# Own projections at seven fixed places of each steady tile

**Trace summary.** One profiled execution on the slowest core, in us unless ns is written; L12 is line 12 of the kernel. 1 busy time (PEld: TensorE's weight loads), 2 busy tenths in 40 slices (PEclk: granted clock), 3 DMA queues, 4 the chain that ended last, 5 costly groups with the idle time before them and its releaser, 6 DMA issues.

```text
span 729.0 us, 18579 instructions; the slowest of 8 cores (701.1 to 729.0 us)
## 1 busy us (share of the span) xinstructions
PE 617.3 (85%) x7710; PEld 568.5 (78%) x7710; DVE 429.5 (59%) x1186; ACT 248.1 (34%) x537; POOL 267.1 (37%) x388
## 2 busy tenths in 40 slices
PE   2899948899898982689899979989999989898794
PEld 1889947798787872679788878888888878787694
DVE  2938896776868501145667683666668855623323
ACT  4913112031312100435444525626354428222202
POOL 6603149393858402047434242333333533000000
PEclk9999979799999955899999998999999979869688
DMA  8926242133322216854622311313131230303232
GB/s 237 181 67 157 75 88 45 35 92 80 63 49 63 49 34 163 220 177 120 150 61 93 113 40 34 120 34 119 23 130 39 85 116 3 112 7 116 96 111 100
DMA packets 60676, 67.35 MB, mean 92 GB/s; under 512 B 30808, under 2 KB 45016, under 8 KB 60592
## 3 DMA queue, kind: packets, MB, share of 16 engines
q1 hardware_dynamic: 55920, 65.85, 32.5%
q10 hardware_dynamic: 4672, 0.31, 0.4%
HBM read 56.61 MB, written 8.13 MB: 89 GB/s over the span
## 4 chain that ended last, share of the span: by engine, by line
PE 40%; DVE 9%; ACT 7%; DMA 3%; issue 2%; SPq 1%; DVEq 0%; ACTq 0%
PE bank L1962 14%; PE bank L1956 11%; PE bank L1952 3%; PE bank L2052 3%; PE bank L2185 2%; DMA y_raw<-s_y_chunks 2%; DMA own_w<-in_w_in 2%; PE bank L2028 2%; PE bank L2138 2%; PE bank L2122 1%; PE bank L2044 1%; PE bank L1970 1%; ACT L1516 1%; ACT neg_z L1446 1%; ACT sg L1495 1%
## 5 line engine op out<-in xcount | busy, mean ns | idle before, releaser
L1956 PE MATMUL bank<-h_ext,own_w 128*128 128x136 f32 (+1 forms) x704 | 115.2, 313 | 26.1 <-DMA own_w<-in_w_in 18.5
L1956 PEld LDWEIGHTS bank<-h_ext,own_w 128*128 128x128 f32 x704 | 99.3, 208 | 33.8 <-DMA own_w<-in_w_in 17.2
L339 PE MATMUL proj_ps<-h_hi,w_high 128*128 128x384 f32 (+1 forms) x312 | 109.8, 352 | 0.8 <-PEq L195 0.8
L340 PE MATMUL proj_ps<-h_lo,w_high 128*128 128x384 f32 (+1 forms) x312 | 105.0, 336 | 0.0
L341 PE MATMUL proj_ps<-h_hi,w_low 128*128 128x384 f32 (+1 forms) x312 | 104.7, 336 | 0.0
L1402 POOL TENSOR_TENSOR ab_levels<-ab_t,level_masks 128x512 f32<-128x512 f32 x33 | 48.1, 1484 | 69.6 <-DVE ab_t L1754 69.6
L339 PEld LDWEIGHTS proj_ps<-h_hi,w_high 128*128 128x128 f32 x312 | 63.6, 204 | 3.4 <-issue 2.1
L340 PEld LDWEIGHTS proj_ps<-h_lo,w_high 128*128 128x128 f32 x312 | 63.7, 204 | 0.0
L341 PEld LDWEIGHTS proj_ps<-h_hi,w_low 128*128 128x128 f32 x312 | 63.4, 203 | 0.0
L1791 DVE TENSOR_TENSOR t_t<-t_t,bank 128x256 f32<-128x256 f32 (+1 forms) x84 | 33.7, 408 | 48.1 <-PE bank L1962 47.6
L1962 PE MATMUL bank<-t_t,x_m 64*64 64x64 f32 x1312 | 55.5, 226 | 2.8 <-ACT x_m L1446 2.4
(11 more groups left out here) (332 smaller groups left out, 1253.5 us busy)
## 6 DMA issues: line engine op xcount, KB each, us to landing
own_w<-in_w_in SPq DMA_DIRECT2D x10, 2048.0 KB, 11.8
w_raw<-in_w_in SPq DMA_DIRECT2D x13, 512.0 KB, 6.0
own_w<-in_w_up SPq DMA_DIRECT2D x3, 2048.0 KB, 13.2
projected<-proj_out SPq DMA_DIRECT2D x9, 516.5 KB, 4.2
raw<-projected SPq DMA_DIRECT2D x8, 580.5 KB, 6.8
xt<-in_x_window SPq DMA_DIRECT2D x8, 512.0 KB, 6.9
s_u_chunks<-proj_out SPq DMA_DIRECT2D x4, 516.0 KB, 4.8
s_u<-s_u_chunks SPq DMA_DIRECT2D x32, 64.5 KB, 3.7
```

Of the source, the lines that this page charges most:

```text
L339: pe.matmul(out, whi, xhi, start=first, stop=False)
L340: pe.matmul(out, whi, xlo, start=False, stop=False)
L1956: mm = mm_(region(n, EXT - first), wv[:, m, k], e.h_ext[:, k, first:EXT], **ends)
```

**Starting point.**

| | before |
|---|---|
| time, median of 3 runs | 732.7 us (724.7 to 734.65) |
| time of the profiled execution | 730.79 us |
| its span, slowest core (all cores) | 729.0 us (701.1 to 729.0) |
| PE busy (TensorE products) | 617.3 us, 85% |
| PEld busy (weight loads) | 568.5 us, 78% |
| DVE busy (VectorE) | 429.5 us, 59% |
| ACT busy (ScalarE) | 248.1 us, 34% |
| POOL busy (GpSimd) | 267.1 us, 37% |
| PE busy in 344 to 400 us, granted clock | 53.32 of 56 us, 1.00 |
| PE busy in 400 to 456 us, granted clock | 51.17 of 56 us, 0.94 |
| PE busy in 512 to 568 us, granted clock | 54.38 of 56 us, 1.00 |
| PE busy in 568 to 624 us, granted clock | 50.40 of 56 us, 0.91 |

**Reference program.**

```python
h = rmsnorm(x, g_pre)
s5_x, s5_z, rw_p, rw_z, pl_x, pl_z, gate_cols = jnp.split(h @ w_in, IN_SPLITS, axis=-1)
...
def step(s, inp):                       # RWKV-7, one position after the other
    r_t, w_t, k_t, v_t, kk_t, a_t = inp
    sa = jnp.einsum('bhvk,bhk->bhv', s, -kk_t)
    s = s * w_t[:, :, None, :] + sa[..., None] * (kk_t * a_t)[:, :, None, :] + v_t[..., None] * k_t[:, :, None, :]
    return s, jnp.einsum('bhvk,bhk->bhv', s, r_t)
...
merged = gates[:, :, 0] * u_s5 + gates[:, :, 1] * u_rw + gates[:, :, 2] * u_pl
out = merged @ w_o
return x + rmsnorm(out, g_post), ...
```

**Patch.**

`RUN` becomes 6 and holds only for the slots ahead of the first and behind the eighth tile. In the eight slots between, own products are dealt at seven places alone: behind the second `XT` of each of the five levels, and behind `w` and `tw` of the second chunk. Each place takes an equal part of the slot's share; the four of `clump` are counted in at the first place.

```diff
-RUN = 3
+RUN = 6
+HOLES = {("XT", 0, 1), ("XT", 1, 1), ("XT", 2, 1), ("XT", 3, 1), ("XT", 4, 1), ("w", 1), ("tw", 1)}
...
             due = min(round(first + share * so_far / total), len(parts))
-            if due - done >= RUN:
+            holes = [x for x in steps if (x[0], *x[2:]) in HOLES]
+            if 0 <= i < N - 1:
+                if s in holes:
+                    deal(min(round(first + share * (holes.index(s) + 1) / len(holes)), len(parts)))
+            elif due - done >= RUN:
                 deal(due)
```

**Effect.** New time over old: 1.0314, so slower.

| | before | changed |
|---|---|---|
| time, median of 7 runs | 732.7 us (724.7 to 735.67) | 761.8 us (748.44 to 784.39) |
| ratio to the kernel before | 1 | 1.0314, 95% interval 1.0243 to 1.0385 |

The change made the kernel slower by 3.1%, some 23 us. Five of the seven runs of the changed kernel, the profiled one among them, fell in a state in which one half of the chip has a lower clock, so the ratio rests on the other two (752.6 and 756.54 us), and what is read from its trace here comes from cores 0 to 3, the other half. The profiled execution took 748.44 us, the shortest of the seven; that is 17.65 us more than the profiled one of the kernel before.

A forecast was written before the change was run, and what follows sets the result against it. The prediction held that TensorE sets the pace in the steady tiles, so its standing, low clock and changes between kinds of product count. Terms -5 - 8 + 10 = -3 us took 732.7 to about 729 us, range 717 to 746.

The forecast's parts named there:

- the head loses its cover: At a steady tile's head, TensorE stands still about 1.3 us until the masked product is handed over; eight tiles, about 10 us added.
- I add nothing there: Later waits of a level, for VectorE's addition and transposition, lie under four or five products behind the second product; nothing added.
- fewer runs give back 5 us: In eight steady tiles, three or four fewer runs of own products, each really costing 0.15 to 0.2 us, save about 5 us.
- 8 us back from the waits for a bank: At steady tiles' heads, waits for VectorE to empty banks, about 7 us, plus 3 us of lower clock; 8 of 10 return.
- The rival that was named: The new 1.3 us stop drops TensorE's clock in each tile, some 2.5 us a tile, giving about 750 us; slower by over 2%: 0.19.

**Why the prediction was wrong.**

**What happened, and the main cause.** The change was forecast to leave the time about where it was (729 us, 717 to 746) and made it 3.1% slower (ratio 1.0314, 1.0243 to 1.0385). The main cause is that own products were taken from stretches in which TensorE has nothing else to do while a chain of another engine, mostly VectorE's, runs, and laid where they cover little. Three stretches lost their cover: a tile's head (in the seven steady slots measured on one core, waits for the masked product `ab_t` of 7.5 us instead of 0.5), a tile's end (waits for the features, `bC`, of 6.0 us instead of 2.0), and, by way of `RUN = 6`, the slot ahead of the steady ones (5.3 us of standing instead of 0.8). With those three covered again and the seven places kept, the ratio was 0.9996 (0.9936 to 1.0055). The runs at the seven places were shorter there, 3 or 4 own products instead of 4 to 9, so how much shorter runs did of it is not shown, and the steady slots still took 267.8 us where the kernel before had 263.35. Alone, in the kernel before, a bare head cost 1.0136 (1.0056 to 1.0216) and a bare end 1.0069 (1.0021 to 1.0116); with `RUN` at 3 in the slots around the steady ones, the changed kernel was at 1.0256 instead of 1.0314, a difference inside the noise. These parts, 1.4, 0.7 and 0.6%, make most of the 3.1%; the intervals are too wide to say whether a rest remains.

On the slowest core of the two profiles the loss lies in the seven steady slots, 285.2 us instead of 263.5: 12.55 us more of standing and, as a consequence of the stops, 9.15 more of busy time at a granted clock of 0.90 instead of 0.96. On the median core the standing grew as much (17.9 to 30.0 us) and makes up the whole growth of 11.65 us.

**Step: the head loses its cover, 1.3 us in each tile, about 10 us.** Right in place and size for the standing. In the seven steady slots measured on one core the waits for `ab_t` rose from 0.5 to 7.5 us, and one more stop of 1.2 us at the same place has no releaser in the profile; together that is about 1.2 a tile. The step left out the two tiles that also need the products with `rho`: there TensorE waited 3.7 us for `rb_t` in each. In slot 7, where both kernels have this wait, it was 1.9 us before.

**Step: "I add nothing there" for the later waits of a level.** Here the prediction failed first. It looked at the waits inside a level, those for VectorE's addition and transposition, which did stay small, put nothing on them, and gave no term to the end of the tile. The stretch from the spread of the norms to the next tile's first products lasts 6.9 us in either kernel, as the next tile's products wait there for VectorE's features (536.74 to 543.61 us before, 385.91 to 392.79 after). Before, 5 to 7 own products stood in it; the seven places leave 4, and the waits for `bC` rose from 2.0 to 6.0 us in seven tiles. With 0 or 1 left there, in the kernel before, they were 13.0 us.

**Step: the slots around the steady ones were given no term.** The diff's first line, `RUN = 6`, acts only there. In the slot ahead of the steady ones TensorE stood 5.3 us instead of 0.8, and the slot took 41.8 us instead of 38.05; with `RUN` back at 3 it took 38.15. Of its waits the longest, 2.3 us for `gate`, is one for a bank that ScalarE empties; three more (`t_m`, `x_m` and `ak_t`, 0.7 to 1.5 us each on the cores where they show) are stretches that the longer runs left bare.

**Step: fewer runs give back 5 us.** The prediction took three or four runs of own products fewer in a tile to be worth 0.15 to 0.2 us each. Not seen. In one tile at full clock (core 2, 508.79 to 543.61 us before, 510.48 to 547.12 after, 34 own products in each) the listed waits are 0.24 + 0.54 + 0.23 = 1.01 us before and 1.20 + 0.24 + 0.23 + 0.16 + 0.19 + 0.81 = 2.83 after. Without them the tile takes 34.82 - 1.01 = 33.81 and 36.64 - 2.83 = 33.81 us: three runs fewer are worth nothing that can be seen, and the term should have been 0. The fixed part read from runs of 6 and 10 was put on TensorE as a cost, but it does not lengthen the tile.

**Step: 8 us back from the waits for a bank.** A run of own products that found its bank, the buffer that products are written to, not yet emptied by another engine stood still; the prediction expected these stops and the low clock behind one of them back. The waits themselves went: 3.0 and 2.4 us to none, 1.5 to 0.7, so 6.2 us in the steady slots. But a new one of the same kind, 2.3 us for `gate`, came up ahead of them, and the rest, put on the clock, did not come back: the median granted clock of the steady slots went from 0.96 to 0.945.

**The rival that was named.** The sentence for the other side, a stop at each tile's head that drops the clock, gave 750 us; the measured ratio times 732.7 is 755.7. Its mechanism is there, but not in each tile, and the near number is in part luck, since the standing at the tile's end and ahead of the steady slots, which it does not hold, makes up for that. The same stops, 0.81 and 1.20 us, left the clock alone on one core (next product 1.14 us, slot 36.1 us) and brought it down on another (granted clock 0.50, 1.97 us, slot 39.6 us). With TensorE kept busy by repeated products at the head, the steady slots ran at 0.99 instead of 0.945 and took 270.3 instead of 275.0 us on the median core, and 275.2 instead of 285.2 where they were longest. So the stops do bring the clock down, and on the slowest core that is up to 9 or 10 of 21.7 us; the standing is the larger part. The whole was still at 1.0288, with a longer stretch behind the steady slots (96.65 instead of 92.85 us) whose cause stays open. The Trainium skill, "TensorE: Matmul & The Clock Gate", section "What's actually happening", says that the gate follows how busy the engine has been and has two levels, 1.2 and 2.4 GHz; the granted clocks of 1.00 and 0.50 agree with these two levels, while the product's 1.14 and 1.97 us are not in a ratio of two.

**Range and chances.** Slower by over 2% had been given 0.19. The steps that failed all leaned to the same side: one gain that was not there, one that came only in part, and two stretches that were not looked at.

**What to carry to other kernels.**

Independent work that is strewn between dependent steps is a cover, and its worth depends on where it stands: before it is moved, list every stretch in which the busiest engine would have only dependent work, with the length of the other engine's chain, and see that enough is left in each (here the chain at a tile's end lasts 6.9 us, and leaving 4 of 5 to 7 products under it showed up as waits of 0.8 us in a tile). A place with no wait in the profile may be one that is covered well, so the absence of waits there is no reason to take the work away. The Trainium skill, "Perfetto Trace Analysis", section "Optimization Strategy", advises to find the gaps on the busiest engine and what blocks each; here that reading of the changed kernel's trace named `ab_t` and `bC`, and with work put back into those gaps, and `RUN` at 3 again, the time returned (ratio 0.9996).

**What the runs showed of the hardware.**

TensorE's granted clock fell from 1.00 to 0.50 at two stops of 0.81 and 1.20 us with 1.4 us of products between them, shorter than the 2.98 us that went ahead of a fall in the kernel before; and the same stops on another core, in the same execution, let it stay at 1.00. That makes slots of the same program differ by 3.5 us from core to core (36.1 and 39.6 us). With repeated products in the place of the stops the clock of these slots was 0.99 (median of the cores) instead of 0.945. Runs of the own products cost no visible time by their number: 34 products in 7 or in 10 runs left 33.81 us of work in a tile in both.
